# Modulation sums by transposes, 64-row score matmuls, routing chunk by chunk, second norm on two engines

### Which function is being tuned?

```python
mod = (silu(cond) @ w_mod + b_mod).reshape(bc, 6, 1, D_MODEL)      # two conditioning rows
h = rms_norm(x, norm_mix) * (1.0 + mod[:, 1]) + mod[:, 0]
proj = h @ w_in                      # split: short conv, windowed attention, RWKV-7
mix = concat([y_conv, y_att, y_rw]) @ w_out
x = x + mod[:, 2] * mix
h2 = rms_norm(x, norm_ffn) * (1.0 + mod[:, 4]) + mod[:, 3]
x = x + mod[:, 5] * hier_moe(h2)     # logits h2 @ rg_w (4) and h2 @ re_w (32), top 1 of 4, top 2 of 8
```

### What does the change do?

1. w_mod comes in pieces of 512 columns and half of the contraction. `mod_piece` has four matmuls a piece, one for each column group, and two pieces fill one bank, a block; SP learns from `mod_half` that the first half's buffer is free. A DVE copy takes 512 columns. `mod_turn` transposes the copy in four steps into bank 7, and `mod_sum` on DVE adds the four groups (one reduction) and b_mod for each block. The turn lags by one block. The constant "pick" goes. In the first phase DVE's multiplication of the first norm is done at the third block.
2. `BK` holds each key tensor once; DVE writes it directly in front step 7. `scores` multiplies 64 rows at a time, the two heads in turn, into two banks.
3. `Kd` likewise: no memsets, one ACT copy a group; `att_scores` gives the two heads' key matmuls in turn, then the two mask matmuls.
4. The routing logits use three banks, one for each token tile, and go chunk by chunk; three DVE additions take the place of one. The last zero-filling matmul stands behind the htok transposes.
5. In the second norm ACT modulates the context tokens only; DVE modulates the latent ones (`second_sample`), a chunk behind its own multiplication.

```diff
-            b = pr.open(pe, f"mod{n}", 6 if n < N_MOD1 else None)
-            for c in range(KC):
-                g = c % 4
-                last = mm(b[32 * g:32 * g + 32, 0:UC], scond[:, c, :], mod_stream[n % 2][:, c, :],
-                          start=(c < 4), stop=(c >= 4))
-            pr.close(last, f"mod{n}")
-
-        def mod_turn(n):
-            name = "mod_first" if n < N_MOD1 else "mod_rest"
-            pr.copied(pe, f"mod{n}")
-            if n in (0, N_MOD1):
-                pr.open(pe, name, 7)
-            for j in range(UC // P):
-                first = n in (0, N_MOD1) and j == 0
-                end = n in (N_MOD1 - 1, N_MOD - 1) and j == UC // P - 1
-                last = mm(bank[7][:, 0:P], mod_part[n % 2][:, j * P:(j + 1) * P],
-                          ck("pick", P, P - 2 - 2 * (n * UC // P + j)), start=first, stop=end)
-            if n in (N_MOD1 - 1, N_MOD - 1):
-                pr.close(last, name)
+            blk, second = n // 2, n % 2
+            if not second:
+                mod_bank[0] = pr.open(pe, f"mod{blk}", 6 if n < N_MOD1 else None)
+            for g in range(4):
+                last = mm(mod_bank[0][32 * g:32 * g + 32, :], scond[:, 4 * second + g, :],
+                          mod_stream[n % 2][:, g, :], start=not second, stop=bool(second))
+            if second:
+                pr.close(last, f"mod{blk}")
+            else:
+                last.then_inc(sem("mod_half"), 1)
+
+        def mod_turn(blk):
+            pr.copied(pe, f"mod{blk}")
+            b = pr.open(pe, f"modt{blk}", 7)
+            for j in range(MC // P):
+                last = nc.tensor.transpose(b[:, j * P:(j + 1) * P], mod_part[blk % 2][:, j * P:(j + 1) * P],
+                                           ident)
+            pr.close(last, f"modt{blk}")
...
-            pe.wait_ge(sem("padded_ready"), l + 1)
+            pe.wait_ge(sem("decayed_ready"), l + 1)
             for t in range(TILES):
-                for h in range(2):
-                    b = pr.open(pe, f"g{l}_{t}_{h}")
-                    for w in range(2):
-                        last = mm(b[:, w * 256:(w + 1) * 256], BK[w][h][:, t * P:(t + 1) * P],
-                                  AR[q][:, t, :, :], start=True, stop=True)
-                    pr.close(last, f"g{l}_{t}_{h}")
+                halves = [pr.open(pe, f"g{l}_{t}_{h}") for h in range(2)]
+                for w in range(2):
+                    for h, b in enumerate(halves):
+                        last = mm(b[:, w * 256:(w + 1) * 256], BK[w][HALF[h], t * P:(t + 1) * P],
+                                  AR[q][HALF[h], t, :, :], start=True, stop=True)
+                        if w:
+                            pr.close(last, f"g{l}_{t}_{h}")
...
-                token_major(l, "tokb", rn, "decayed_ready")
-                token_major(l, "tokk", K_, "decayed_ready")
+                token_major(l, "tokb", BK[0], "decayed_ready")
+                token_major(l, "tokk", BK[1], "decayed_ready")
...
-                pe.wait_ge(sem("kd_zero"), 1)
-            for i in range(2):
-                b = pr.open(pe, f"s{u}_{i}", att_bank())
-                if q == 0:
-                    for h in (i, i + 2):
-                        last = mm(b[:, (h // 2) * P:(h // 2 + 1) * P], qT[:, 2 * g + h // 2, 0:P],
-                                  Kd[g][i][:, 0:P], start=True, stop=True)
-                else:
-                    mm(b[:, 0:3 * P], qT[:, 2 * g + hs[0] // 2, q * P:(q + 1) * P], Kd[g][i][:, P:4 * P],
-                       start=True, stop=True)
-                    off = (2 - q) * P
+            halves = [pr.open(pe, f"s{u}_{i}", att_bank()) for i in range(2)]
+            if q == 0:
+                for c in range(2):
+                    for i, b in enumerate(halves):
+                        last = mm(b[:, c * P:(c + 1) * P], qT[HALF[i], 2 * g + c, 0:P], Kd[g][HALF[i], 0:P],
+                                  start=True, stop=True)
+                        if c:
+                            pr.close(last, f"s{u}_{i}")
+            else:
+                for i, b in enumerate(halves):
+                    mm(b[:, 0:3 * P], qT[HALF[i], 2 * g + hs[0] // 2, q * P:(q + 1) * P],
+                       Kd[g][HALF[i], P:4 * P], start=True, stop=True)
+                off = (2 - q) * P
+                for i, b in enumerate(halves):
                     last = mm(b[:, off:off + P], ident, ck("att", P, (q - 1) * P), start=False, stop=True,
                               skip_group_check=True)
-                pr.close(last, f"s{u}_{i}")
+                    pr.close(last, f"s{u}_{i}")
...
-        b = pr.open(pe, "route", 7)
-        for t in range(TILES):
-            for c in range(KC):
-                if t == 0:
-                    pe.wait_ge(sem("h_ready"), KC + 2 * (c + 1))
-                last = mm(b[:, t * 36:(t + 1) * 36], h2T[:, c, t * P:(t + 1) * P], rtw[:, c, :],
+        route = [pr.open(pe, f"route{t}", (6, 7, pr.place["ss2"][0])[t]) for t in range(TILES)]
+        for c in range(KC):
+            pe.wait_ge(sem("h_ready"), KC + (c + 1))
+            pe.wait_ge(sem("h_sample_ready"), KC + (c + 1))
+            for t in range(TILES):
+                last = mm(route[t][:, 0:36], h2T[:, c, t * P:(t + 1) * P], rtw[:, c, :],
                           start=(c == 0), stop=(c == KC - 1))
-        pr.close(last, "route")
-        zero_bank(pr.place["ss2"][0])
+                if c == KC - 1:
+                    pr.close(last, f"route{t}")
...
                 pr.close(last, f"htok{t}{j}")
+        zero_bank(pr.place["ss2"][0])
         pe.wait_ge(sem("asg_ready"), 1)
...
-            if n >= 2:
-                pr.filled(sp, f"mod{n - 2}")
+            if n >= 2 and n % 2 == 0:
+                sp.wait_ge(sem("mod_half"), n // 2)
+            elif n >= 2:
+                pr.filled(sp, f"mod{(n - 2) // 2}")
...
-                act.wait_ge(sem("decayed_ready"), l + 1)
-                if l:
-                    pr.filled(act, f"g{l - 1}_2_1")
-                for w, src in enumerate((rn, K_)):
-                    for h in range(2):
-                        ins = f(BK[w][h][HALF[h], :], src[HALF[h], :], ACT.Copy)
-                        if w and h:
-                            L.sig(ins, "padded_ready", hold=False)
-                        else:
-                            L.step(ins, hold=False)
...
-                L.step(f(Kd[g][0][HALF[0], :], b[HALF[0], :], ACT.Copy), hold=False)
-                L.free(f(Kd[g][1][HALF[1], :], b[HALF[1], :], ACT.Copy), pr, f"kdup{g}", hold=False)
+                L.free(f(Kd[g], b[:, :], ACT.Copy), pr, f"kdup{g}", hold=False)
...
-        modulate(2, (0, 1))
+        modulate(2, (0,))
...
+        def mod_sum(blk):
+            b = pr.filled(dve, f"modt{blk}")
+            part = mod[:, 4 * blk:4 * blk + 4, :]
+            four = b[:, :].rearrange("p (j g s) -> p j g s", j=4, g=4)[:, :, :, 0:2]
+            L.free(v.reduce_sum(part, four.rearrange("p j g s -> p j s g"), AX.X), pr, f"modt{blk}")
+            L.step(tt(part, part, wide(pk("b_mod", 4 * blk, 4), 2), ALU.add))
...
-                L.step(tt(tiles3(rn), tiles3(rn), eb, ALU.mult), hold=False)
-                L.sig(tt(tiles3(K_), tiles3(K_), eb, ALU.mult), "decayed_ready")
+                if l:
+                    pr.filled(dve, f"g{l - 1}_2_1")
+                    pr.filled(dve, f"tokk{l - 1}")
+                L.step(tt(tiles3(BK[0]), tiles3(rn), eb, ALU.mult), hold=False)
+                L.sig(tt(tiles3(BK[1]), tiles3(K_), eb, ALU.mult), "decayed_ready")
...
-            for g in range(2):
-                for h in range(2):
-                    ins = v.memset(Kd[g][h][HALF[1 - h], :], 0.0)
-                    if g and h:
-                        L.sig(ins, "kd_zero", hold=False)
-                    else:
-                        L.step(ins, hold=False)
...
+        def second_sample(c):
+            dve.wait_ge(sem("n_ready"), 3 + c)
+            cols = STREAMS[1][0]
+            L.sig(ts(h2T[:, c, cols], n1[:, c, cols], gain[:, 1, c, 1:2], mod[:, 24 + c, 1:2], ALU.mult, ALU.add),
+                  "h_sample_ready", hold=False)
+
         for c in range(KC):
             L.sig(tt(n1[:, c, :], xT[:, c, :], rstd, ALU.mult), "n_ready", hold=False)
+            if c:
+                second_sample(c - 1)
+        second_sample(KC - 1)
...
-        b = pr.filled(dve, "route")
-        L.free(tt(lg, b[:, 0:TILES * 36].rearrange("p (t e) -> p t e", t=TILES),
-                  pk("rt_b", 0, 36)[:, None, :].to_broadcast([P, TILES, 36]), ALU.add), pr, "route")
+        for t in range(TILES):
+            b = pr.filled(dve, f"route{t}")
+            L.free(tt(lg[:, t, :], b[:, 0:36], pk("rt_b", 0, 36), ALU.add), pr, f"route{t}",
+                   hold=t == TILES - 1)
```

89 lines of the change are left out of this document (47 added, 42 removed).

### Where does the old version spend its time?

How to read it: one execution, slowest core, us unless ns; L and a number is a source line. 1 busy time by engine, 2 the same in 40 slices (tenths; PEclk the granted TensorE clock), 3 DMA queues, 4 the chain that set the end, 5 groups by cost and what they waited for, 6 DMA issues and landing times. The chain is left out here.

```text
span 2140.6 us, 25970 instructions
## 1 busy us (share of the span) xinstructions
PE 1888.7 (88%) x10030; PEld 1093.6 (51%) x10030; DVE 649.4 (30%) x1525; ACT 397.1 (19%) x785; POOL 153.9 (7%) x230
## 2 busy tenths in 40 slices
PE   6999778898799999999689997889879999999994
PEld 3556666675444444344345565677654344434432
DVE  3034566535111111111122436674431111111112
ACT  1022334213110110111111123342131111011001
POOL 0002022120000000000000111122000000000000
PEclk8999999998899999999889999999979999999997
DMA  8551000013799999999666310000239999999992
GB/s 327 212 201 45 25 1 1 16 35 123 326 425 427 426 426 426 420 424 423 268 263 236 138 35 16 1 1 16 71 148 418 426 426 426 426 424 422 422 422 96
DMA packets 48836, 525.03 MB, mean 245 GB/s; under 512 B 5616, under 2 KB 7664, under 8 KB 13808
## 3 DMA queue, kind: packets, MB, share of 16 engines
q1 hardware_dynamic: 42272, 506.13, 57.5%
q0 software_dynamic: 4320, 15.73, 1.9%
q10 hardware_dynamic: 2160, 2.03, 0.3%
HBM read 518.63 MB, written 5.24 MB: 245 GB/s over the span
## 5 line engine op out<-in xcount | busy, mean ns | idle before, releaser
L1579 PE MATMUL bank<-arena 128*64 128x512 f32 x2048 | 453.6, 595 | 0.8
L1579 PEld LDWEIGHTS bank<-arena 128*64 128x64 f32 x2048 | 145.9, 136 | 261.4 <-issue 260.7
L1594 PE MATMUL bank<-arena 128*64 128x512 f32 x1024 | 226.8, 594 | 22.5 <-ACT arena L1692 20.8
L480 PE MATMUL bank<-arena 128*128 128x385 f32 x704 | 236.5, 492 | 3.6 <-ACT arena L902 3.6
L480 PEld LDWEIGHTS bank<-arena 128*128 128x128 f32 x704 | 133.3, 193 | 92.6 <-issue 6.7
L863 POOL TENSOR_TENSOR arena<-arena,const 128x256 f32<-128x256 f32 x168 | 123.3, 758 | 752.8 <-DVE arena L1218 588.0
L1586 PE MATMUL bank<-arena 128*128 128x384 f32 (+2 forms) x768 | 174.9, 384 | 1.8 <-DVE arena L1676 1.8
L1586 PEld LDWEIGHTS bank<-arena 128*128 128x128 f32 x768 | 123.3, 190 | 59.8 <-issue 27.8
L1594 PEld LDWEIGHTS bank<-arena 128*64 128x64 f32 x1024 | 71.7, 135 | 157.1 <-issue 129.0
L1240 DVE TENSOR_TENSOR arena<-arena,bank 128x384 f32<-128x384 f32 x176 | 95.9, 553 | 143.6 <-PE bank L570 111.4
L1672 DVE TENSOR_TENSOR arena<-arena,bank 128x512 f32<-128x512 f32 x32 | 22.0, 687 | 337.7 <-PE bank L1579 337.7
(11 more groups left out here) (252 smaller groups left out, 1952.8 us busy)
## 6 DMA issues: line engine op xcount, KB each, us to landing
arena<-in_exp_w SPq DMA_DIRECT2D x198, 2048.0 KB, 14.6
arena<-in_w_mod SPq DMA_DIRECT2D x48, 1024.0 KB, 5.7
arena<-in_w_in SPq DMA_DIRECT2D x22, 1024.0 KB, 8.5
arena<-in_w_out SPq DMA_DIRECT2D x8, 768.0 KB, 4.2
h_rows<-arena SPq DMA_DIRECT2D x2, 1536.0 KB, 5.3
const<-in_const SPq DMA_DIRECT2D x1, 2215.0 KB, 11.1
arena<-in_w_out_rw SPq DMA_DIRECT2D x2, 1024.0 KB, 4.7
x_sb<-in_xT SPq DMA_DIRECT2D x1, 1536.0 KB, 6.5
```

The costliest lines, as they stand in the source:

```text
L480: last = mm(b[:, 0:W - 2], w[:, c, j * P:(j + 1) * P], hT[:, c, 1:W - 1], start=(c == 0), stop=(c == KC - 1))
L1579: last = mm(b[HALF[j], :], Xg[:, c, j, :], unit[2 * m + j][:, c * DE:(c + 1) * DE], start=(c == 0), stop=(c == KC - 1))
L1594: last = mm(b[HALF[j], :], hidT[:, f_, j, :], unit[4 + j][:, lo:lo + 512], start=(f_ == 0), stop=(f_ == FC - 1))
```

### How fast was the old version?

| | us |
|---|---|
| median of three runs | 2144.01 |
| lowest, highest | 2141.39, 2144.49 |
| profiled execution | 2142.51 |
| its span | 2140.6 |
| PE busy | 1888.7 (88%) |
| PE's load of weights busy | 1093.6 (51%) |
| DVE busy | 649.4 (30%) |
| ACT busy | 397.1 (19%) |
| POOL busy | 153.9 (7%) |
| mean granted PE clock | 0.961 |

### Did it help?

The edit saved 2.2% of the run time.

| | before | after |
|---|---|---|
| median, us | 2143.45 (4 runs) | 2093.39 (4 runs) |
| lowest, highest | 2141.39, 2144.49 | 2092.67, 2098.63 |
| profiled execution | 2142.51 | 2098.63 |
| its span | 2140.6 | 2096.7 |

The ratio is 0.9778, with a 95% interval of 0.9762 to 0.9794: 2.2% faster. The forecast was 2098, inside 2079 to 2120.

A forecast was written before the change was run, and what follows sets the result against it. PE bounds the input projection, transfers the experts, and waits between engines the lanes and tail. The terms sum to -22.4 us a layer, -44.8 in two, taking 2142.5 to 2098, range 2079 to 2120.

The forecast's parts named there:

- projection's pairs: Input projection: a pair of w_mod pieces takes 2.41 us instead of 3.19; -7.2 a layer.
- lane 3: Fourth lane of the recurrent mixer: shorter scores take 2.7 off PE, of which POOL's gate lets 2.4 through; -2.4 a layer.
- the routing: Tail: with routing matmuls run chunk by chunk, logits are whole at 521.1 to 523.0 instead of 528.7; tail -5.9 a layer.
- lane 2: Third lane of the mixer: masks already run back to back, so shorter scores buy little; -1.0 a layer.
- mode changes: Scores and attention enter and leave row mode some 24 times a layer, 0.14 each, half on the path; +1.5 a layer.
- the forecast's sign: Sign (a) in the new profile: w_mod pairs of 2.4 without idle ahead of their transposes, projection 109 long instead of 116.4.
- Bytes and double buffer stay, so fewer PE instructions buy nothing: First mod phase: PE waits for the w_mod transfers, so nothing is gained there; the phase as a whole +0.2.
- the end of the phase: First mod phase: four transposes and two DVE instructions replace a pick step and one add; +0.2.
- rival 2: PE's clock falls with less for PE to do in lanes and tail: +10 a layer, 2118; chance 0.10.
- nothing that stands between 261.50 and ACT waits for anything else: Lane 1: what the scores lose in length, the second LoRA step gains; -3.2 of the lane's -4.7.
- rival 1: Row halves don't overlap: scores stay at 5.35, lanes give -2.2 instead of -11.0 a layer, total 2116; chance 0.12.
- rival 3: A matmul in the other row half waits until the one before has left the array: slower, 2170; chance 0.04.

The follow-up runs named there:

- heads_apart: The changed kernel with each head's two score matmuls one behind the other instead of the heads in turn; 2093.5 us, ratio 0.9770 to the kernel before.
- multiply_late: The changed kernel with the two first-norm multiplications on DVE back at the end of the first mod phase; 2102.6 us, ratio 0.9817 to the kernel before.
- lora_first: The changed kernel with lane 1's first LoRA pair ahead of the attention step that shares its place; 2091.3 us, ratio 0.9759 to the kernel before.
- scores_alone: The kernel before with the 64-row scores alone (BK written by DVE, no ACT copies); 2135.1 us, ratio 0.9970.
- att_alone: The kernel before with the attention part alone (Kd once, 64-row score matmuls in turn, no memsets); 2139.7 us, ratio 0.9990.
- mod_alone: The kernel before with the modulation part alone, including the first norm's multiplication at the third block; 2122.5 us, ratio 0.9917.
- tail_alone: The kernel before with second norm on two engines, routing chunk by chunk and the last zero-filling matmul behind the transposes; 2129.3 us, ratio 0.9944.
- route_alone: The kernel before with routing chunk by chunk and the zero-filling matmul behind the transposes, ACT still modulating both streams; 2129.1 us, ratio 0.9945.

### Why was the prediction right, point by point?

The time and the sign held, 2093.4 against 2098, and so did the terms of the projection's pairs, of lane 3 and of the routing. But that the sum came so near is in part luck, for misses of opposite sign lie under it. By the two profiles, and as a mean of the layers, projection, lane 0 and lane 2 gave 6.1 less than forecast, the first phase and the tail 3.8 more, and the 1.5 for mode changes is nowhere seen as a loss of its own.

**Input projection.** Right: 2.35 a pair against 2.41. Of the projections without a half-clock stretch, 116.4 before and 109.6 in layer 1 of `heads_apart`, the difference is 6.8 against 7.2. That layer is the only one of 18 with the new pairs whose projection is free of such a stretch; the other 17 took 111.0 to 112.6, where the forecast's sign had 109. In layer 0 of after such a stretch at the start takes 2.9 of it back (a clock of 0.97 over its 112.4):

```profile
46.37:158.81 112.44, 110.89 (x438) 58.89 (x438) 26.90 (x60) 19.56 (x39) 0.00 (x0) 0.97 0.56 222
```

**First mod phase.** Wrong: -1.7 and -1.5 against +0.2. (The phase varies: 27.5 to 29.5, mean 28.3, in 16 layers of the eight kernels that have it as in after, 28.1 to 31.7, mean 29.7, in ten of the five that have it as before: -1.3.) The step that failed is "Bytes and double buffer stay, so fewer PE instructions buy nothing": with the same bytes the last piece began 2.3 and 2.8 sooner (2.2 in the mean of the traces). The forecast's own term, the end of the phase, was too small: +0.6 and +1.3 instead of +0.2, with a DVE copy of 512 columns, transposes and sums behind the last piece. `multiply_late` shows what a DVE multiplication in that place would have cost on top.

**Lanes 0 and 1.** Level 0 came 1.25 earlier in lane 0 (forecast 1.1), and PE's waits on the rotary step, 3.2 in both layers, are gone (groups of PE, before and after):

```profile
L649 PE MATMUL bank<-arena,const 128*64 128x512 f32 x16 | 4.3, 614 | 3.2 <-DVE arena L1318 3.2
```

```profile
L651 PE MATMUL bank<-arena,const 128*64 128x512 f32 x16 | 3.9, 604 | 0.0
```

That is 1.6 a layer against 1.5. Yet lane 0 as a whole gave -1.2 at best, because rival 2 took part of it: its mean clock fell from 0.98 to 0.93 and 0.95. In the three layers without a half-clock stretch at the lane's start it took 94.5 to 94.6, which is -2.4 against -2.9. The forecast gave this rival a tenth as an alternative; it came true beside the forecast, at a part of its price. In lane 1 the step "nothing that stands between 261.50 and ACT waits for anything else" failed: ACT's own queue did, behind DVE's maxima. `lora_first` shows it: with the order exchanged the second LoRA step comes at S + 6.7 instead of S + 11.5 and S + 10.8. That lane 1 came out near the forecast all the same (-3.5 and -6.3 against -4.7) is not its sum's doing: `scores_alone` gave 0.9 and 1.1 there where 3.2 was forecast, `att_alone` nothing where 1.5 was. Where the rest comes from stays open; `mod_alone`, which changes nothing in lane 1, shows 2.5 and 1.4 of it.

**Lane 2.** Forecast -1.0, measured +0.1 and +0.8. `att_alone` gave lane 2 a tenth of a us. The maxima come back to back, as forecast, but gain less (groups of DVE, before and after; 16 units in both layers):

```profile
L1334 DVE TENSOR_REDUCE arena<-bank 128x1 f32<-128x384 f32 x32 | 17.7, 556 | 14.8 <-PE bank L692 14.8
```

```profile
L1336 DVE TENSOR_REDUCE arena<-bank 128x1 f32<-128x384 f32 x32 | 16.3, 552 | 13.2 <-PE bank L697 13.2
```

Idle and busy time together fell from 32.5 to 29.5, 0.2 a unit against 0.3. At the lane's start the shorter scores buy nothing, because DVE is still at an attention unit and PE has no free bank after two tiles (timeline of PE, after):

```profile
339.39 2.00 PE L528 MATMUL bank<-arena 64*128 64x256 f32 x16
...
343.36 1.14 PE L528 MATMUL bank<-arena 64*128 64x256 f32 x8 [1.98 <-DVE arena L1227]
```

The masks begin at S + 3.1 (342.53) where they began at S + 2.9 (350.42), PE waits 1.98 for the first of them ahead of the third tile, which the forecast priced at nothing or 0.3, and level 0 starts at S + 7.65 instead of S + 7.5. PE's mean clock in this lane fell as well, from 0.98 to 0.95 and 0.93. How much of the loss is the clock's stays open.

**Lane 3.** Right, -2.4; 2.1 of it are the scores' (`scores_alone`), 0.3 come with the tail (`tail_alone`). 24 score records and the way to the next instruction take 3.07 instead of 5.29. Twelve twos at 0.215 are 2.6, half of before; the other 0.5 stands in gaps at the start, around the third tile and at the end. So rival 1 falls. The Trainium skill, "TensorE: Matmul & The Clock Gate", Part 3, gives 3.07 times for four row tiles, 77% of the full gain; for these two halves the trace shows all of it while the records run, and 2.2 of a possible 2.65 with the gaps.

**Tail.** -6.0 by `tail_alone`, against -5.9, but nearly all of it from the routing's order and from the zero-filling matmul's new place, and only 0.2 to 0.4 a layer, by the traces of `tail_alone` and `route_alone`, from the second norm on two engines. In the whole change it was 7.8, with the half clock of PE placed more kindly: the routing matmuls took 7.5 instead of the 8.9 of `tail_alone`, and the two matmul groups behind the choice of experts took 1.52 + 0.83 instead of 2.41 + 1.47.

**Mode changes and rival 3.** No drain per change of half: the records of the two halves start 0.007 apart, where rival 3 needed some 0.2 at each change. Entering and leaving the row mode costs some 0.1 each: in lane 0, behind 128-row transposes, the second records start 0.32 after the first instead of 0.22, and in lane 3 the next step starts 0.31 after the last records instead of 0.22. That is the size of the 0.14 taken for it.

### What carries over to other kernels?

Price a shorter step by the queue that the next step's input stands in, on every engine, and not by the wait that a row names. A group's idle time is a sum over all stages: PE's 3.9 us of waiting for masks, over eight lanes, all stood in the two lanes 2. Work taken off PE where another engine then sets the pace leaves idle time, and the clock behind it can take the gain back: look for needed work to put there, which here was worth some 8 us by the ratios, as against 6 for the shorter scores alone. Where several matmul groups share a source that arrives in chunks, run all groups chunk by chunk.

### What did the runs show of the hardware?

Two 64-row matmuls in different row halves run at once: their records start 0.007 apart, each half at the 0.215 a record of the full array, also when each half's two matmuls stand together in program order (3.08 against 3.07 for 24 records). Spare matmuls that do no more than fill idle PE time went with a granted clock of 1.00 instead of 0.82 and 0.96 instead of 0.72 over the stretches that they stand in. Half-clock stretches did not fall at the same places in each layer and kernel with the same program: seven of ten unfilled starts of lane 0 had one.
